# Folding the odd layer's output weights on VectorE instead of GpSimd

## The chip, the cores and the metric

The kernel runs on one core of one Trainium2 chip. The metric is the device time of one execution in microseconds (us). Of the kernel before there are three timed runs: 2422.76, 2427.47 and 2428.58 us, median 2427.47 us. A core has TensorE (PE, matmuls; its weight loads are shown as PEld), VectorE (DVE), ScalarE (ACT), GpSimd (POOL) and SyncE (SP, here it only issues transfers). Each engine runs its own queue in order, and they meet at semaphores.

## What is computed

A two-layer encoder trunk on 800 tokens (528 and 272, 16 of each are meta tokens), model width 1024, feed-forward width 2816, all in float32:

```python
for layer in range(2):
    h = h + 0.5 * swiglu(rms_norm(h), w_gate, w_up, w_down)
    hn = rms_norm(h)
    if layer % 2 == 0: h = h + even_mixer(hn, ...)      # attention and pooling
    else:              h = h + fourier_mixer(hn, w_out)
    h = h + 0.5 * swiglu(rms_norm(h), ...)
y = rms_norm(h)[:, 16:]

def fourier_mixer(h, w_out):                  # the odd layer
    f = fft2(h in 4 groups of 256 channels, over positions and channels).real
    return f @ w_out                          # 1024 x 1024
```

## The kernel before, in words

Every float32 matmul is made of three: each operand is split into a high part (rounded to the matmul's type) and a low part (the rest), and high x high, high x low and low x high are summed. So each block of weights goes through a chain: SP loads it into `raw` (six slots of 512 columns), ACT writes the rounded copy `w_hi`, DVE subtracts it from the source and writes `w_lo`, PE uses both. Six slots (`NS`) hold the units of `w_hi`, `w_lo` and `w_sum` in turn. `weights_to(k)` (L908 on ACT, L1334 on DVE) makes the units up to a few ahead of unit k, always in the same order. On DVE the loop also makes, two units ahead of `w_lo`, those sums of weight blocks that the feed-forward layers need (`weight_sum`, into `w_sum`).

The odd layer's output projection is the loop over eight blocks m of 128 output columns (`for m in range(KD)`, L1296 on ACT, L1998 on DVE, L2451 on PE). Because the real Fourier transform is symmetric, the input is folded into an even and an odd half, and so is the weight: a load of 1152 columns (`w_fourier`, three `raw` slots, so two loads fit) holds 512 columns a, 512 columns b and 128 further columns. Each m has three units: "even" (a + b), "raw" (the 128 columns) and "odd" (b - a); unit WF[m] is the even one. The sums a + b and b - a are written to `w_sum` by `fold` on POOL (L848), one after the other for all m, behind the small copies of the Fourier stage. A fold waits for its load and until PE has freed the slot.

For each m PE does 27 matmuls of 404 columns (12 even, 3 raw, 12 odd) into two of four banks, and before m it waits until the odd result of m - 2 has been added to `h` (`four_added`). DVE for each m: four additions of the even result to `h` (L2005, L2006), two `w_lo` (L1332), four additions of the odd result (L2015, L2016), one more `w_lo`, and three operations that write `xf_lo`, the low part of the next layer's input (L1377), which wait for ACT's `xf_hi` (L949); ACT starts that when the odd additions of m are done. A load of `w_fourier` for m goes into the slots of m - 2, and SP starts it when the last `w_lo` of m - 2 is done:

```python
elif before in LAST_UNIT:
    sp.wait_ge(w_ready, LO_AT[LAST_UNIT[before]])
```

In the same way the first loads of the following feed-forward layer (`gate_up`) wait for the last `w_lo` of m = 6 and m = 7.

Of the kernel before, what the change touches and what calls it, by code (L numbers as in the profile page):

```python
# [8 lines left out]
P = 128  # L9
# [5 lines left out]
KD = D_MODEL // P  # L15
# [116 lines left out]
NS = 6  # L132
# [35 lines left out]
W_UNITS = []  # L168
LOADS = []
# [8 lines left out]
WIN, WOUT, WF = [], [], []  # L178
# [206 lines left out]
def build(nc, x, gains, sinks, ident_in, alibi_in, alibi_end_in, sink_end_in, edges_in, pool_w_in,  # L385
# [6 lines left out]
    def sb(name, shape, dt=f32):  # L392
        return ctx.enter_context(nc.sbuf_tensor(name, shape, dt))
# [8 lines left out]
    def sem(name):  # L402
        return ctx.enter_context(nc.semaphore(name))

    def as32(ap):

        return ap.bitcast(f32)

    h = sb("h", [P, KD, T])
    raw = sb("raw", [P, RING * QUARTER])  # L410
# [18 lines left out]
        ("g0", [P, T], f32), ("g1", [P, T], f32), ("up", [P, T], f32), ("p5", [P, TH], f32)])  # L429
    gate = (g0, g1)  # L430
    (w_sum, _, xf32, _, act32, square_g, sum_sq_g) = scope([
        ("w_sum", [P, NS, QUARTER], f32),
        ("xfh32", [P, 7, KP, TH], f32), ("xf32", [P, 7, KP, TH], f32),
        ("acth32", [P, 7, 2, TH], f32), ("act32", [P, 7, 2, TH], f32),
        ("square_g", [P, T], f32), ("sum_sq_g", [P, T], f32)])

    (_, plain_hi_act, _, plain_lo_act) = scope([
        ("before_ph", [P, WL + 2 * XF], f32), ("plain_hi_act", [P, CMAX, T], f32r),
        ("fill_ph", [P, AC - CMAX * T], f32), ("plain_lo_act", [P, CMAX, T], f32r)])
    (_, plain_act_h32, _, plain_act) = scope([  # L440
        ("before_p32", [P, WL + 2 * XF], f32), ("plain_act_h32", [P, CMAX, T], f32),
        ("fill_p32", [P, AC - CMAX * T], f32), ("plain_act", [P, CMAX, T], f32)])
# [81 lines left out]
    fold_done = sem("fold_done")  # L524
# [6 lines left out]
    unit_done = sem("unit_done")  # L531
# [64 lines left out]
    def loaded(engine, load):  # L596
        engine.wait_ge(raw_full[LOADS[load].place], LOADS[load].full)

    def raw_cols(u):
        at = LOADS[u.of[u.kind]].at + u.at  # L600
        return raw[:, at:at + u.cols]

    def quarter(u, name):
        at = LOADS[u.of[name]].at
        return raw[:, at:at + QUARTER]
# [5 lines left out]
    def w_hi_of(n):  # L611
        cols = W_UNITS[n].cols
        return kept_hi[:, KEPT[n]:KEPT[n] + cols] if n in KEPT else w_hi[:, n % NS, 0:cols]

    def w_lo_of(n):
        cols = W_UNITS[n].cols
        return kept_lo[:, KEPT[n]:KEPT[n] + cols] if n in KEPT else w_lo[:, n % NS, 0:cols]
# [127 lines left out]
    def _(pool):  # L745
# [42 lines left out]
        def network(f, name):  # L788
            first = GU[f][0] + 8
            if f in EARLY:  # L790
                for n in range(1, KD - 2):
                    add_square(f, n)
                low_parts(GU[f][0], GU[f][0] + 1)
                add_square(f, KD - 2)
                low_parts(GU[f][0] + 1, GU[f][0] + 7)
                add_square(f, KD - 1)
                low_parts(GU[f][0] + 7, first)
            else:
                low_parts(GU[f][0], first)
            power(norm_of(name))  # L800
            low_parts(first, DN[f][0])
# [9 lines left out]
        for g, w in enumerate(POOL_WINDOWS):  # L811
            pool.wait_ge(pad_done, 3)
            pool.wait_ge(in_evac, g + 1)
            u = u_pad[:, g, :]
# [19 lines left out]
            a, b = POOL_AT[0], POOL_AT[1] + L_SAMPLE  # L834
# [10 lines left out]
        power(norm_of("mix_1"))  # L845
        pool.wait_ge(yx_zero, 2)

        def fold(m):  # L848

            for n in (WF[m], WF[m] + 2):  # L850
                u = W_UNITS[n]
                loaded(pool, u.of[u.kind])
                pool.wait_ge(unit_done, n - NS + 1)
                at = LOADS[u.of[u.kind]].at
                a, b = raw[:, at:at + 4 * P], raw[:, at + 4 * P:at + 8 * P]
                if u.kind == "even":
                    nc.gpsimd.tensor_tensor(w_sum[:, n % NS, :], a, b, ALU.add).then_inc(fold_done, 1)
                else:
                    nc.gpsimd.tensor_tensor(w_sum[:, n % NS, :], b, a, ALU.subtract).then_inc(fold_done, 1)

        cd = 0
        for kind, g in CD_ORDER:
            if kind == "cd":
                cd += 1
                pool.wait_ge(cd_done, 8 * cd)
                for (dst, src) in ((yx_hi, y_hi), (yx_lo, y_lo)):
                    for s, (rows, _) in enumerate(FT):
# [1 line left out]
                        last = nc.gpsimd.tensor_copy(dst[0:rows, c, g:g + 1],  # L869
                                                     src[0:rows, g % 2, c, GROUP:GROUP + 1])  # L870
                        last.then_inc(yx_done, 1)
        for m in (0, 1):
            fold(m)
        for m in range(KD):

            if 1 <= m < KD - 1:
                fold(m + 1)
        network(3, "ffn2_1")
        for part, n in enumerate(END_TILES):
            pool.wait_ge(end_var, part + 1)  # L880
# [423 lines left out]
    def _(dve):  # L1304
        V = nc.vector
        summed, made = [0], [0]

        def weight_sum(n):

            u, out = W_UNITS[n], w_sum[:, n % NS, :]  # L1310
            if n >= NS:
                dve.wait_ge(unit_done, n - NS + 1)
            for name in {"S1": ("A21", "A22"), "S2": ("A11",), "S4": ("A12",), "S3": ("A21", "A11")}[u.kind]:
                loaded(dve, u.of[name])
            if u.kind == "S1":
                ins = V.tensor_tensor(out, quarter(u, "A21"), quarter(u, "A22"), ALU.add)  # L1316
            elif u.kind == "S2":
                dve.wait_ge(sum_made, SUM_AT[n - 1])
                ins = V.tensor_tensor(out, w_sum[:, (n - 1) % NS, :], quarter(u, "A11"), ALU.subtract)
            elif u.kind == "S4":  # L1320
                dve.wait_ge(sum_made, SUM_AT[n - 1])
                ins = V.tensor_tensor(out, quarter(u, "A12"), w_sum[:, (n - 1) % NS, :], ALU.subtract)
            else:
                ins = V.tensor_tensor(out, quarter(u, "A21"), quarter(u, "A11"), ALU.subtract)
            ins.then_inc(sum_made, 1)

        def weight_lo(n):

            u = W_UNITS[n]
            dve.wait_ge(w_hi_done, HI_AT[n])  # L1330
            source = raw_cols(u) if u.kind[0] != "S" and u.kind not in ("even", "odd") else w_sum[:, n % NS, 0:u.cols]
            V.tensor_tensor(w_lo_of(n), source, as32(w_hi_of(n)), ALU.subtract).then_inc(w_ready, 1)  # L1332

        def weights_to(k, limit=N_UNITS):  # L1334

            while made[0] <= min(k + LO_AHEAD, limit - 1):
                while summed[0] <= min(made[0] - LO_AHEAD + SUM_AHEAD, limit - 1):
                    if W_UNITS[summed[0]].kind[0] == "S":
                        weight_sum(summed[0])
                    summed[0] += 1  # L1340
                if made[0] not in LOW_AT:
                    weight_lo(made[0])
                made[0] += 1
# [185 lines left out]
        def ffn(f, norm_before, norm_after):  # L1529
# [103 lines left out]
            def lead():  # L1633

                n0, n1, J = GU[f][0], GU[f][1], f * FF_TILES
                weights_to(n0)
                late_squares(f, 0, 3)
                t1_sum(f)
                late_squares(f, 3, 6)
                weights_to(n0 + 1)  # L1640
                late_squares(f, 6, KD)
                weights_to(n0 + 2)
                variance(norm_before)
                t2_sum(f)
                weights_to(n0 + 3)
                diagonal(norm_before)
                form_low(f, "T1")

                weights_to(n1)
                less_t2(f, "N4")  # L1650
                weights_to(n1 + 1)
                spread(norm_before)
                plain_gate(0, J)
                weights_to(n1 + 2)
                less_t2(f, "T3")
                product(0, J)
                act_sum(0, J, "T1")
                weights_to(n1 + 3)
                form_low(f, "T2")
                act_form_low(0, "B11")  # L1660
# [337 lines left out]
        for m in range(KD):  # L1998
            even, odd = banks[:, 4 + 2 * (m % 2), :], banks[:, 5 + 2 * (m % 2), :]
# [618 lines left out]
```

## Time and profile before

| | us |
|---|---|
| median of the three runs | 2427.47 |
| the profiled execution's own time | 2429.15 |
| its span (first to last instruction) | 2427.4 |
| the output projection of the odd layer on PE | 1858.85 to 1905.14 |
| PE busy over the span | 2376.9 (98%) |
| DVE busy over the span | 1800.5 (74%) |
| POOL busy over the span | 420.2 (17%) |

All times below are from the start of the span. A row of the timeline is: start, duration, engine, line, operation, out<-in, partitions x elements, count; in brackets the idle time before it and what ended that. A duration runs until the result is visible; the next instruction of the same engine starts a little earlier, so the distance between two starts is what an instruction takes away from its engine.

### The profile page before, as it was taken

The page shows a single profiled execution, that of the slowest core. Times are in us where ns is not written, and L with a number is a line of the kernel's source. Part 1 is how long each engine was busy: PE and PEld are TensorE (multiplying, and loading weights), DVE is VectorE, ACT ScalarE, POOL GpSimd, SP SyncE. Part 2 cuts the span into 40 slices and gives each one's busy share as a digit, 9 for nine tenths or more (in the row PEclk, how much of TensorE's full clock was granted, in tenths as well). Part 3 has the DMA queues.
Part 4 walks back from the last instruction along what each step waited for, and adds up shares of the span by engine and source line. Part 5 has one row for each costly group of instructions (what it writes and reads, how often), then busy time and mean ns, then how long its engine had stood idle before and what let it go on. Part 6 is the DMA issues. An engine that isn't in the chain of part 4 may idle for free.

```text
span 2427.4 us, 37376 instructions
## 1 busy us (share of the span) xinstructions
PE 2376.9 (98%) x13308; PEld 2320.9 (96%) x13308; DVE 1800.5 (74%) x3300; ACT 1271.4 (52%) x2400; POOL 420.2 (17%) x460
## 2 busy tenths in 40 slices
PE   8999999999899999999999999999999999999998
PEld 8999999999579999999998999999999899999997
DVE  7878878653758778778677877877655887887764
ACT  7555555531655655655555565565543565555552
POOL 1111111106002111111112111111102211111110
PEclk9999999999999999999999999999999999999999
DMA  5555555422003555555524555555421455555552
GB/s 154 121 123 123 127 122 122 109 91 74 18 23 74 123 117 127 114 119 129 116 74 96 126 117 122 122 122 122 107 74 40 120 122 122 122 122 127 127 114 72
DMA packets 141880, 260.85 MB, mean 107 GB/s; under 512 B 16128, under 2 KB 25728, under 8 KB 141568
## 3 DMA queue, kind: packets, MB, share of 16 engines
q1 hardware_dynamic: 89856, 164.06, 24.1%
q0 software_dynamic: 51840, 94.39, 23.4%
q8 instruction: 108, 1.77, 0.3%
q14 instruction: 76, 0.62, 0.1%
HBM read 255.25 MB, written 3.15 MB: 106 GB/s over the span
## 4 chain that ended last, share of the span: by engine, by line
PE 91%; DVE 4%; issue 2%; ACT 2%; DMA 1%; POOL 0%; SPq 0%; DVEq 0%; POOLq 0%; ACTq 0%
PE banks L2128 17%; PE banks L2129 17%; PE banks L2127 17%; PE banks L2039 12%; PE banks L2200 7%; PE banks L2201 7%; PE banks L2202 7%; PE banks L2032 3%; PE banks L2146 2%; PE banks L2337 1%; DVE w_lo L1332 1%; PE banks L2315 0%; ACT xf_hi L949 0%; PE banks L2303 0%; PE banks L2075 0%
## 5 line engine op out<-in xcount | busy, mean ns | idle before, releaser
L2127 PE MATMUL banks<-xf_hi,w_hi 128*128 128x400 f32 (+2 forms) x2352 | 804.2, 342 | 7.8 <-issue 4.5
L2128 PE MATMUL banks<-xf_lo,w_hi 128*128 128x400 f32 (+2 forms) x2352 | 805.5, 342 | 0.0
L2129 PE MATMUL banks<-xf_hi,w_lo 128*128 128x400 f32 (+2 forms) x2352 | 803.7, 342 | 0.0
L2127 PEld LDWEIGHTS banks<-xf_hi,w_hi 128*128 128x128 f32 x2352 | 441.2, 188 | 11.0 <-issue 9.1
L2129 PEld LDWEIGHTS banks<-xf_hi,w_lo 128*128 128x128 f32 x2352 | 443.5, 189 | 0.0
L906 ACT ACTIVATE w_hi<-w_sum 128x512 fp32r<-128x512 f32 x480 | 295.4, 626 | 281.9 <-DVE w_sum L1316 133.5
L2128 PEld LDWEIGHTS banks<-xf_lo,w_hi 128*128 128x128 f32 x2352 | 441.4, 188 | 0.3
L776 POOL DMA_DIRECT2D w_lo<-gate_up_dram x264 | 228.6, 868 | 1110.3 <-ACT w_lo L905 1098.6
L905 ACT ACTIVATE w_lo<-raw 128x512 fp32r<-128x512 f32 x360 | 225.6, 627 | 233.5 <-PE banks L2129 127.8
L1332 DVE TENSOR_TENSOR w_lo<-w_sum,w_hi 128x512 fp32r<-128x512 f32 x480 | 333.2, 695 | 8.3 <-ACT w_hi L906 8.2
L906 ACT ACTIVATE w_hi<-raw 128x512 fp32r<-128x512 f32 (+2 forms) x456 | 272.3, 602 | 72.4 <-PE banks L2039 72.4
L2200 PE MATMUL banks<-act_hi,w_hi 128*128 128x400 f32 (+2 forms) x896 | 306.5, 342 | 1.9 <-issue 1.4
L2201 PE MATMUL banks<-act_lo,w_hi 128*128 128x400 f32 (+2 forms) x896 | 305.1, 341 | 0.0
L2202 PE MATMUL banks<-act_hi,w_lo 128*128 128x400 f32 (+2 forms) x896 | 305.0, 340 | 0.0
L1618 DVE SCALAR_TENSOR_TENSOR h<-banks,h 128x400 f32<-128x400 f32 (+4 forms) x624 | 249.2, 445 | 21.4 <-PE banks L2202 20.5
L2200 PEld LDWEIGHTS banks<-act_hi,w_hi 128*128 128x128 f32 x896 | 168.2, 188 | 6.7 <-issue 4.4
L2201 PEld LDWEIGHTS banks<-act_lo,w_hi 128*128 128x128 f32 x896 | 168.2, 188 | 0.0
L2202 PEld LDWEIGHTS banks<-act_hi,w_lo 128*128 128x128 f32 x896 | 168.2, 188 | 0.0
L776 POOL DMA_DIRECT2D w_lo<-down_dram x96 | 82.9, 864 | 387.6 <-ACT w_lo L905 376.1
L1593 DVE TENSOR_TENSOR act_lo<-act,act_hi 128x400 fp32r<-128x400 f32 (+2 forms) x192 | 119.7, 630 | 40.5 <-ACT act_hi L1039 40.5
L1316 DVE TENSOR_TENSOR w_sum<-raw 128x512 f32<-128x512 f32 x116 | 84.3, 727 | 86.4 <-PE banks L2129 86.1
L1135 ACT ACTIVATE up<-banks 128x400 f32<-128x400 f32 (+2 forms) x84 | 42.0, 500 | 176.6 <-PE banks L2129 176.6
(240 smaller groups left out, 3416.0 us busy)
## 6 DMA issues: line engine op xcount, KB each, us to landing
raw<-gate_up_dram SPq DMA_DIRECT2D x352, 256.0 KB, 4.8
w_lo<-gate_up_dram POOLq DMA_DIRECT2D x264, 256.0 KB, 5.9
raw<-down_dram SPq DMA_DIRECT2D x128, 256.0 KB, 4.6
w_lo<-down_dram POOLq DMA_DIRECT2D x96, 256.0 KB, 6.2
raw<-down_rest_dram SPq DMA_DIRECT2D x64, 192.0 KB, 2.4
raw<-w_in_dram SPq DMA_DIRECT2D x20, 256.0 KB, 3.3
raw<-w_fourier_dram SPq DMA_DIRECT2D x8, 576.0 KB, 3.6
raw<-w_out_dram SPq DMA_DIRECT2D x16, 256.0 KB, 3.3
```

Source lines behind the costliest of these rows:

```text
L776: pool.dma_start(w_lo[:, n % NS, 0:u.cols], source(LOADS[u.of[u.kind]].what), accum_op=ALU.add).then_inc(low_made[n % NS], 16)
L905: A.activation(w_lo[:, n % NS, 0:u.cols], source, ACT.Copy, scale=-1.0).then_inc(negative_done, 1)
L906: A.activation(w_hi_of(n), source, ACT.Copy).then_inc(w_hi_done, 1)
L1332: V.tensor_tensor(w_lo_of(n), source, as32(w_hi_of(n)), ALU.subtract).then_inc(w_ready, 1)
L1618: last = V.scalar_tensor_tensor(h[:, m, t:t + n], banks[:, bank, c0:c0 + n], 0.5, h[:, m, t:t + n], ALU.mult, ALU.add)
L2039: ins = M.matmul(banks[:, bank + half, 0:cols], a, b[:, half * cols:(half + 1) * cols], start=first and j == 0, stop=last and j == 2)
L2127: M.matmul(out, a_hi, b_hi, start=fresh and k == 0, stop=False, skip_group_check=True)
L2128: M.matmul(out, a_hi, b_lo, start=False, stop=False, skip_group_check=True)
L2129: ins = M.matmul(out, a_lo, b_hi, start=False, stop=k == KP - 1, skip_group_check=True)
L2200: M.matmul(out, a_hi, b_hi, start=fresh and k == 0, stop=False, skip_group_check=True)
L2201: M.matmul(out, a_hi, b_lo, start=False, stop=False, skip_group_check=True)
L2202: ins = M.matmul(out, a_lo, b_hi, start=False, stop=k == 1, skip_group_check=True)
```

## The change

The two folds of each m leave POOL's queue and are issued by DVE, inside the loop of `weights_to` that already makes the sums of the feed-forward layers: a fold is issued as soon as that loop comes to it, two units ahead of the `w_lo` that DVE makes next. Its waits (the load, the slot) are the same, now in DVE's queue.

```diff
@@ POOL
-        def fold(m):
-            for n in (WF[m], WF[m] + 2):
-                u = W_UNITS[n]
-                loaded(pool, u.of[u.kind])
-                pool.wait_ge(unit_done, n - NS + 1)
-                at = LOADS[u.of[u.kind]].at
-                a, b = raw[:, at:at + 4 * P], raw[:, at + 4 * P:at + 8 * P]
-                if u.kind == "even":
-                    nc.gpsimd.tensor_tensor(w_sum[:, n % NS, :], a, b, ALU.add).then_inc(fold_done, 1)
-                else:
-                    nc.gpsimd.tensor_tensor(w_sum[:, n % NS, :], b, a, ALU.subtract).then_inc(fold_done, 1)
...
-        for m in (0, 1):
-            fold(m)
-        for m in range(KD):
-            if 1 <= m < KD - 1:
-                fold(m + 1)
@@ DVE
+        def fold(n):
+            u = W_UNITS[n]
+            loaded(dve, u.of[u.kind])
+            dve.wait_ge(unit_done, n - NS + 1)
+            at = LOADS[u.of[u.kind]].at
+            a, b = raw[:, at:at + 4 * P], raw[:, at + 4 * P:at + 8 * P]
+            if u.kind == "even":
+                V.tensor_tensor(w_sum[:, n % NS, :], a, b, ALU.add).then_inc(fold_done, 1)
+            else:
+                V.tensor_tensor(w_sum[:, n % NS, :], b, a, ALU.subtract).then_inc(fold_done, 1)
@@ DVE, weights_to
                     if W_UNITS[summed[0]].kind[0] == "S":
                         weight_sum(summed[0])
+                    elif W_UNITS[summed[0]].kind in ("even", "odd"):
+                        fold(summed[0])
                     summed[0] += 1
```

DVE's queue at the start of the projection, from the last operation of the Fourier stage (`px_lo`) to the first addition to `h`, before (L1332 is `w_lo`):

```order
L1995 TENSOR_TENSOR px_lo<-banks,px_hi 66x404 [waits pd_hi]
L1332 TENSOR_TENSOR w_lo<-w_sum,w_hi 128x512 [waits w_hi_done]
L1332 TENSOR_TENSOR w_lo<-raw,w_hi 128x128 [waits w_hi_done]
L1332 TENSOR_TENSOR w_lo<-w_sum,w_hi 128x512 [waits w_hi_done] x2
L1332 TENSOR_TENSOR w_lo<-raw,w_hi 128x128 [waits w_hi_done]
L1332 TENSOR_TENSOR w_lo<-w_sum,w_hi 128x512 [waits w_hi_done]
L2005 TENSOR_TENSOR h<-banks,h 128x265 [waits unit_done]
```

The same place now (L1316 is the fold of an even unit, L1318 of an odd one, L1325 is `w_lo`, L2000 the first addition):

```order
L1990 TENSOR_TENSOR px_lo<-banks,px_hi 66x404 [waits pd_hi]
L1316 TENSOR_TENSOR w_sum<-raw 128x512 [waits unit_done,raw_full0]
L1318 TENSOR_TENSOR w_sum<-raw 128x512 [waits unit_done,raw_full0]
L1325 TENSOR_TENSOR w_lo<-w_sum,w_hi 128x512 [waits w_hi_done]
L1316 TENSOR_TENSOR w_sum<-raw 128x512 [waits unit_done,raw_full3]
L1325 TENSOR_TENSOR w_lo<-raw,w_hi 128x128 [waits w_hi_done]
L1325 TENSOR_TENSOR w_lo<-w_sum,w_hi 128x512 [waits w_hi_done]
L1318 TENSOR_TENSOR w_sum<-raw 128x512 [waits unit_done,raw_full3]
L1325 TENSOR_TENSOR w_lo<-w_sum,w_hi 128x512 [waits w_hi_done]
L1316 TENSOR_TENSOR w_sum<-raw 128x512 [waits unit_done,raw_full0]
L1325 TENSOR_TENSOR w_lo<-raw,w_hi 128x128 [waits w_hi_done]
L1325 TENSOR_TENSOR w_lo<-w_sum,w_hi 128x512 [waits w_hi_done]
```

Five folds now stand between `px_lo` and the first addition to `h`: even and odd of m = 0, even and odd of m = 1, and, as the fifth, the even one of m = 2. The fifth waits for a load (`raw_full0`) that SP starts only when the `w_lo` of the odd unit of m = 0 is done, three rows further up.

Further on, in the loop over m, DVE's queue between the last even addition and the first odd addition of m = 0, now:

```order
L2001 TENSOR_TENSOR h<-banks,h 128x135
L1318 TENSOR_TENSOR w_sum<-raw 128x512 [waits unit_done,raw_full0]
L1325 TENSOR_TENSOR w_lo<-w_sum,w_hi 128x512 [waits w_hi_done]
L1316 TENSOR_TENSOR w_sum<-raw 128x512 [waits unit_done,raw_full3]
L1325 TENSOR_TENSOR w_lo<-raw,w_hi 128x128 [waits w_hi_done]
L2010 TENSOR_TENSOR h<-banks,h 128x265 [waits even_added,unit_done]
```

Before, the two `w_lo` stood there alone. Now the odd fold of m + 2 and the even fold of m + 3 stand beside them, for m = 0 to 4; for m = 5 only the odd fold of m = 7 is left, and then none.

## Rows read from the trace of the kernel before

**Rows 1.** The page: busy time by engine, and the chain that ended last.
```profile
PE 2376.9 (98%) x13308; PEld 2320.9 (96%) x13308; DVE 1800.5 (74%) x3300; ACT 1271.4 (52%) x2400; POOL 420.2 (17%) x460
PE 91%; DVE 4%; issue 2%; ACT 2%; DMA 1%; POOL 0%; SPq 0%; DVEq 0%; POOLq 0%; ACTq 0%
```

**Rows 2.** Chain of waits, in order of time: start, us, what.
```profile
1859.54 3.64 DMA raw<-w_fourier_dram
...
1863.24 1.30 POOL w_sum L857
...
1900.61 6.44 DMA raw<-gate_up_dram
...
1911.79 12.76 PE banks L2146 x72
```

**Rows 3.** Timeline of DVE, one undisturbed turn of m.
```profile
1894.06 0.28 DVE L2016 TENSOR_TENSOR h<-h,banks 128x135 f32<-128x135 f32 x1
1894.27 0.68 DVE L1332 TENSOR_TENSOR w_lo<-w_sum,w_hi 128x512 fp32r<-128x512 f32 x1
1895.72 1.28 DVE L1377 SCALAR_TENSOR_TENSOR xf_lo<-h,gain,xf_hi 128x384 fp32r<-128x384 f32 x3 [0.78 <-ACT xf_hi L949]
1896.92 0.42 DVE L2005 TENSOR_TENSOR h<-banks,h 128x265 f32<-128x265 f32 x1
...
1898.01 0.68 DVE L1332 TENSOR_TENSOR w_lo<-w_sum,w_hi 128x512 fp32r<-128x512 f32 x1
1898.61 0.28 DVE L1332 TENSOR_TENSOR w_lo<-raw,w_hi 128x128 fp32r<-128x128 f32 x1
...
1899.70 0.28 DVE L2016 TENSOR_TENSOR h<-h,banks 128x135 f32<-128x135 f32 x1
1899.90 0.68 DVE L1332 TENSOR_TENSOR w_lo<-w_sum,w_hi 128x512 fp32r<-128x512 f32 x1
```

**Rows 4.** Timeline of DVE, from the Fourier stage to the end of m = 0.
```profile
1857.49 0.57 DVE L1995 TENSOR_TENSOR px_lo<-banks,px_hi 66x404 fp32r<-66x404 f32 x1 [1.86 <-ACT px_hi L1293]
1858.01 0.69 DVE L1332 TENSOR_TENSOR w_lo<-w_sum,w_hi 128x512 fp32r<-128x512 f32 x1
...
1865.84 1.38 DVE L1332 TENSOR_TENSOR w_lo<-raw,w_hi 128x128 fp32r<-128x128 f32 x1
...
1868.03 0.28 DVE L2016 TENSOR_TENSOR h<-h,banks 128x135 f32<-128x135 f32 x1
```

**Rows 5.** Timeline of POOL, the fold beside the stretched `w_lo`.
```profile
1865.77 1.31 POOL L859 TENSOR_TENSOR w_sum<-raw 128x512 f32<-128x512 f32 x1 [1.23 <-PE banks L2032]
```

**Rows 6.** DVE's existing weight sums: count, duration ns min/median/max.
```profile
L1316 DVE TENSOR_TENSOR w_sum<-raw x116: 674/685/2383, 39.3 to 2340.8; 128x512 f32<-128x512 f32 x116
```

**Rows 7.** ACT's first high part of the projection, timeline.
```profile
1857.36 0.62 ACT L906 ACTIVATE w_hi<-w_sum 128x512 fp32r<-128x512 f32 x1
```

**Rows 8.** The eight loads of `w_fourier`, from issue to landing.
```profile
DMA to landing us min/median/max: 3.3/3.6/5.1
```

**Rows 9.** Timeline of PE: starts after waits, and two pairs of neighbours.
```profile
1858.85 0.42 PE L2032 MATMUL banks<-pd_hi,w_hi 128*128 128x404 f32 x1 [1.93 <-DVE w_lo L1332]
...
1860.60 0.54 PE L2032 MATMUL banks<-pd_hi,w_hi 128*128 128x404 f32 x1
1860.94 0.54 PE L2032 MATMUL banks<-pd_lo,w_hi 128*128 128x404 f32 x1
...
1868.20 0.35 PE L2032 MATMUL banks<-pd_hi,w_hi 128*128 128x404 f32 x1
1868.39 0.34 PE L2032 MATMUL banks<-pd_lo,w_hi 128*128 128x404 f32 x1
...
1894.40 0.45 PE L2032 MATMUL banks<-pd_hi,w_hi 128*128 128x404 f32 x1 [1.68 <-DVE h L2016]
```

**Rows 10.** Stretches: PE, PEld, DVE, ACT, POOL busy, granted clock, DMA share, GB/s.
```profile
1860.00:1864.00 4.00, 4.00 (x17) 3.94 (x16) 1.47 (x5) 0.00 (x0) 0.76 (x1) 0.66 0.76 215
1892.00:1896.00 4.00, 2.32 (x13) 1.99 (x13) 3.22 (x7) 1.62 (x4) 2.38 (x2) 1.00 0.01 3
```

## The prediction

> **What bounds the kernel now.** I read the page first. PE is busy for 98% of the span, and the chain that ended last lies on PE for 91% [rows 1]. So a change on DVE or POOL counts only where PE waits for them, or where it makes PE wait. The share over the whole span doesn't tell about the stage of the change, so I went to PE's timeline there. Between 1858.85 and 1905.14 us PE starts after waits: one of 1.93 us for the first `w_lo`, and later ones, such as 1.68 us, for the additions to `h` on DVE [rows 9]. DVE sets the pace in the second half of this stage. The chain of waits agrees: it runs from the load of m = 2 over POOL's fold, then over DVE, then over the first `gate_up` load (6.44 us) to PE at 1911.79 [rows 2]. After that PE goes on.
>
> DVE's timeline gives the pace. Call T(m) the moment when the odd additions of m are done. T(4) = 1894.06 + 0.28 = 1894.34 and T(5) = 1899.70 + 0.28 = 1899.98, a turn of 5.64 us [rows 3]. T(0) = 1868.03 + 0.28 = 1868.31 [rows 4]. So five turns took 31.67 us, 6.33 each: some are longer than 5.64. What makes them longer is seen at 1865.84, where the small `w_lo` of 128 columns took 1.38 us [rows 4], against 0.28 in the undisturbed turn [rows 3]; POOL's fold ran from 1865.77 for 1.31 us beside it [rows 5]. So an operation of DVE that overlaps a fold on POOL can be stretched until the fold ends.
>
> PE itself needs, at 0.19 us from matmul to matmul (1868.20 to 1868.39) [rows 9], 27 x 0.19 = 5.1 us for one m. It is ahead of DVE, but may begin m + 2 only at T(m).
>
> **What the change takes away.** POOL's 16 folds. POOL is busy 17% of the span [rows 1], and nobody gains from its being free: its next work, the transfers of the next layer, waits for ACT's negated copies (`negative_done`), not for a place in the queue. The gain is on DVE: no stretched operations, so a turn costs 5.64 instead of 6.33 us on average; over five turns 31.67 - 28.20 = 3.5 us.
>
> **What it adds, in the steady turns.** A fold on DVE has the shape of the sums that DVE makes already, 685 ns median [rows 6], and takes away from its queue what a `w_lo` of the same shape does: 1898.61 - 1898.01 = 0.60 us [rows 3]. The idle time in a turn is 0.78 us, ahead of `xf_lo` [rows 3], but the new order puts both folds elsewhere, between the even and the odd additions, so they hide behind nothing. A turn becomes 5.64 + 2 x 0.60 = 6.84 us for m = 1 to 4, and 6.24 for m = 5.
>
> Does the load of an even fold come in time? Turn m runs from T(m-1) to T(m), and the even fold in it is that of m + 3. Its load is started when the turn's first `w_lo`, that of the odd unit of m + 1, is done: 1894.27 + 0.68 = 1894.95, so T(m-1) + 0.61 [rows 3]. A load can be folded 1863.24 - 1859.54 = 3.70 us after its issue [rows 2], so at T(m-1) + 4.31. The queue comes to that fold at 1898.61 - 1894.34 + 0.60 = 4.87 us. There are 0.56 us to spare and no wait. PE has freed the slot long before: it begins m + 1 at T(m-1) and needs 12 x 0.19 = 2.3 us for the even unit.
>
> **What it adds, at the start.** Before, `px_lo` began at 1857.49, DVE could go on at 1858.01, and ACT had made its first `w_hi` since 1857.36 [rows 4, 7]. Now, in the order shown: folds of m = 0 at 1858.01 and 1858.61; the first is visible at 1858.70, ACT takes 0.62, so the first `w_lo` begins at 1859.36 instead of 1858.01, and PE 1.35 us later, at 1860.20. The even fold of m = 1 at 1859.96, the `w_lo` of 128 columns at 1860.56 (0.20), the odd `w_lo` of m = 0 at 1860.76, done at 1861.44. Only then does SP start the load of m = 2, at 1861.46 instead of 1859.54 [rows 2]. The odd fold and the even `w_lo` of m = 1 follow until 1862.6, and now DVE stands at the fifth fold, for that load: it can begin at 1861.46 + 3.70 = 1865.16. Behind it in the queue stand the two `w_lo` of m = 1 that remain, of which the last, at 1865.96 to 1866.65, releases the load of m = 3, and the additions of m = 0: even from 1866.56 to 1867.65 (1.09, as from 1896.92 to 1898.01) [rows 3], the odd fold of m = 2, `w_lo` until 1868.85, and then the even fold of m = 3, whose load began at 1866.67 and allows it at 1870.37. That is a second wait, of 1.5 us. Then 0.60 for the fold, 0.20 for the small `w_lo`, 1.09 + 0.08 for the odd additions: T(0) = 1872.34, which is 4.03 us later than before.
>
> **The sum.** T(5) = 1872.34 + 4 x 6.84 + 6.24 = 1905.94 against 1899.98: 5.96 later, of which 4.03 come from the start and 1.93 from the turns (9 folds x 0.60 = 5.4 added, 3.5 of stretching gone). Everything that follows hangs on T(5): the last `w_lo` begins at 1899.90, the `gate_up` load at 1900.61, and PE goes on at 1911.79 [rows 2, 3]; PE's own last m also starts from T(5). So the whole rest moves by 6.0 us. The profiled execution took 2429.15 us with a span of 2427.4; it would take 2435.1, or 0.25% more. The median of the runs, 2427.47, is 1.7 us under that execution, so the forecast is 2427.47 + 6.0 = 2433.5 us.
>
> **Bounds.** A fold on DVE can't be under 0.60, and with the stretched ones in the mean of the existing sums it would be some 0.1 more: 11 folds in the path, +1 us. The loads landed within 3.3 to 5.1 us [rows 8]; at 3.3 the two waits at the start shrink by 0.35 each, which gives 5.3 us. I take 3.70, the load that the chain shows alone. At the end, the `gate_up` load of 6.44 us [rows 2] could land as fast as the median one of `w_fourier`, 3.6, which would give back 2.8: with both, 2.5 us is the low end. The upper end is the first rival.
>
> **Rivals.** First, **the late load**, which ends on the slow side. DVE now waits in its own queue where POOL waited before. If a load can be folded more than 4.26 us after its issue (3.70 + 0.56), every turn stalls, and behind the stalled fold stand the odd additions for which PE waits. At the longest landing, 5.1 (folded 0.07 later, as the 3.64 and 3.70 of rows 2 show), each of four turns grows by 0.9 us and each of the two waits at the start by 1.5: 5.96 + 3.6 + 3.0 = 12.6, so 2440 us. For it: 5.1 happened. Against: the median is 3.6 [rows 8], and only one load is in flight at a time now.
>
> Second, **the gate of TensorE's clock**. PE would be idle 6.84 - 5.1 = 1.7 us in every turn. In the stretch 1860 to 1864, behind the wait of 1.93 us, the granted clock was 0.66, partly the level of 1.2 GHz, and matmuls stood 0.34 us apart [rows 9, 10]. At that level an m takes 27 x 0.34 = 9.2 us, more than a turn, and PE would become the bound: up to 5 x 2.4 = 12 us on top, half of that if it came and went, 2440 to 2445 us. Against: behind the 1.68 us at 1894.40 the clock stayed at 1.00 [rows 10], with PE busy for 2.32 of 4 us. The Trainium skill, "TensorE: Matmul & The Clock Gate", section "HAM oscillation — how this bites in real kernels", says that short bursts between repeated waits can throttle the clock again at each wait; by that rule it would be this rival, and the row at 1894 speaks against it.
>
> Third, **the folds fit** and the lost stretching decides: faster or the same. If the folds found DVE's idle time and the start cost nothing, the 3.5 us above would be won: 2424.0 us, 0.14% less. Against it stand the order and the 0.78 us of idle time [rows 3], too little for 1.2. The Trainium skill, "GPSIMD Engine Reference", section "Engine selection", gives elementwise work on a tile to VectorE, GpSimd being about twice as slow for two inputs. The trace agrees on the price, 1.31 against 0.685 us [rows 5, 6]; by the rule alone the change would win, but it doesn't ask which engine sets the pace.
>
> **Chances and range.** A difference of under 0.3%, about 7.3 us, is what a measurement of this kernel can't tell from no change. The forecast (2430 to 2437) has 0.62, the late load 0.14, the clock 0.06, a shift of under 2.5 us or a gain (the third) 0.18. Slower by over 0.3%, from 2434.8 up: both slow rivals and a quarter of the forecast's own range, 0.36. Faster by over 0.3% would take 7.3 us where at most 3.5 are to be won: 0.03. Within: 0.61. The range goes from 2427.5 to 2440, so it takes in most of both.
>
> **What would show it.** Right: DVE's fold of m = 2 starts some 2.5 us after DVE's instruction before it, released by the load, and the one of m = 3 waits again; T(0) near 1872.3; turns of 6.8 us without stretched operations; POOL without folds; PE idle 1.7 us in each turn at full clock; PE's long run of the next layer from 1917.8 instead of 1911.79. Wrong: turns under 6.4 us, a `w_lo` that begins at 1858.0, or a next layer that starts where it did.

## The result, and the profile after

The changed kernel takes 2432.36 us (median of 8 runs, 2429.55 to 2435.86) against 2426.26 us of the kernel before in the same comparison (8 runs): a ratio of 1.0023, 95% interval 1.0015 to 1.0032, or 5.6 us (3.6 to 7.8). A second comparison of the same two kernels, told below (change_again), gives 1.0016 (1.0007 to 1.0024). The forecast was 2433.5 us, 6.0 us slower.

The profiled execution after took 2434.25 us, with a span of 2432.5. In it `px_lo` begins at 1860.32 and not at 1857.49; these 2.83 us arose ahead of the stage, and nothing shows them to be the change's: over the 14 profiles told here `px_lo` begins between 1854.63 and 1860.32, and earliest in e5_twice, which has all folds on DVE. So I count from `px_lo` from here on: before, T(0) = 10.82 and T(5) = 42.49.

DVE's timeline of the changed kernel at the start, to set beside [rows 4]:

```profile
1860.32 0.57 DVE L1990 TENSOR_TENSOR px_lo<-banks,px_hi 66x404 fp32r<-66x404 f32 x1 [1.87 <-ACT px_hi L1274]
...
1862.19 0.69 DVE L1325 TENSOR_TENSOR w_lo<-w_sum,w_hi 128x512 fp32r<-128x512 f32 x1
...
1867.97 0.69 DVE L1316 TENSOR_TENSOR w_sum<-raw 128x512 f32<-128x512 f32 x1 [2.49 <-DMA raw<-w_fourier_dram]
...
1870.95 0.69 DVE L1318 TENSOR_TENSOR w_sum<-raw 128x512 f32<-128x512 f32 x1 [0.39 <-PE banks L2027]
...
1873.26 0.69 DVE L1316 TENSOR_TENSOR w_sum<-raw 128x512 f32<-128x512 f32 x1 [1.02 <-DMA raw<-w_fourier_dram]
...
1874.96 0.28 DVE L2011 TENSOR_TENSOR h<-h,banks 128x135 f32<-128x135 f32 x1
...
1890.31 1.27 DVE L1372 SCALAR_TENSOR_TENSOR xf_lo<-h,gain,xf_hi 128x384 fp32r<-128x384 f32 x3 [0.78 <-ACT xf_hi L930]
...
1892.60 0.68 DVE L1318 TENSOR_TENSOR w_sum<-raw 128x512 f32<-128x512 f32 x1
1893.20 0.68 DVE L1325 TENSOR_TENSOR w_lo<-w_sum,w_hi 128x512 fp32r<-128x512 f32 x1
1893.80 0.68 DVE L1316 TENSOR_TENSOR w_sum<-raw 128x512 f32<-128x512 f32 x1
1894.41 0.28 DVE L1325 TENSOR_TENSOR w_lo<-raw,w_hi 128x128 fp32r<-128x128 f32 x1
```

The first `w_lo` begins 1.87 us behind `px_lo`, as forecast, and the fifth fold stands 2.49 us in DVE's queue for its load. T(0) = 1875.24, which is 14.92 from `px_lo`. The last five rows belong to a turn like that of [rows 3]: nothing is stretched (the small `w_lo` takes 0.28, not the 1.38 of [rows 4]), but two folds stand in the queue at 0.60 each, and the 0.78 us of idle time ahead of `xf_lo` are still there, unused. The turns for m = 1 to 5 are 6.85, 6.84, 6.85, 6.84 and 6.24 us, and T(5) = 48.54, 6.05 later than before.

PE's timeline of the changed kernel, the starts after waits, which answer to [rows 9]:

```profile
1863.02 0.68 PE L2027 MATMUL banks<-pd_hi,w_hi 128*128 128x404 f32 x1 [3.28 <-DVE w_lo L1325]
1882.14 0.46 PE L2027 MATMUL banks<-pd_hi,w_hi 128*128 128x404 f32 x1 [1.37 <-DVE h L2011]
1888.99 0.45 PE L2027 MATMUL banks<-pd_hi,w_hi 128*128 128x404 f32 x1 [1.62 <-DVE h L2011]
1895.83 0.45 PE L2027 MATMUL banks<-pd_hi,w_hi 128*128 128x404 f32 x1 [1.60 <-DVE h L2011]
...
1919.10 0.58 PE L2141 MATMUL banks<-xf_hi,w_hi 128*128 128x384 f32 x2 [0.79 <-ACT w_hi L887]
```

PE now waits in every turn. But it takes up the next layer after only 0.79 us of waiting, 10.24 us behind T(5); before, that was 11.81 us [rows 2, 3]. So here 1.6 of the 6.05 us came back. The experiments ask whether they belong to the change.

Stretches of the changed kernel, columns as in [rows 10]:

```profile
1863.00:1867.00 4.00, 3.98 (x12) 3.95 (x13) 2.49 (x5) 1.47 (x3) 0.00 (x0) 0.50 0.39 123
1884.00:1888.00 4.00, 3.37 (x19) 3.04 (x17) 4.00 (x12) 0.79 (x2) 0.00 (x0) 1.00 0.35 132
1897.00:1901.00 4.00, 4.00 (x23) 3.74 (x21) 3.84 (x10) 1.48 (x4) 0.00 (x0) 1.00 0.44 150
```

Behind the 3.28 us wait TensorE ran at its lower level, 1.2 GHz (0.50). In the turns, with waits of 1.4 to 1.6 us, it kept 2.4 GHz (1.00).

### The profile page after: what moved, and what is told of

Same layout as the page of the kernel before. It is cut to its first block, busy times and chain, and to the rows that moved or that the text cites. A ratio compares the mean times of both kernels' runs of the same rounds, so it can differ in the third digit from the quotient of the medians.

```text
span 2432.5 us, 37376 instructions
## 1 busy us (share of the span) xinstructions
PE 2379.9 (98%) x13308; PEld 2325.9 (96%) x13308; DVE 1803.2 (74%) x3316; ACT 1271.9 (52%) x2400; POOL 400.4 (16%) x444
## 4 chain that ended last, share of the span: by engine, by line
PE 91%; DVE 4%; issue 2%; ACT 2%; DMA 0%; POOL 0%; SPq 0%; DVEq 0%; POOLq 0%; ACTq 0%
PE banks L2123 17%; PE banks L2122 17%; PE banks L2124 17%; PE banks L2034 12%; PE banks L2195 7%; PE banks L2196 7%; PE banks L2197 7%; PE banks L2027 4%; PE banks L2141 2%; PE banks L2332 1%; ACT xf_hi L930 1%; PE banks L2310 0%; PE banks L2070 0%; PE banks L2298 0%; DVE w_lo L1325 0%
## 5 line engine op out<-in xcount | busy, mean ns | idle before, releaser
L1325 DVE TENSOR_TENSOR w_lo<-w_sum,w_hi 128x512 fp32r<-128x512 f32 x480 | 331.1, 690 | 7.8 <-ACT w_hi L887 7.6
L1588 DVE TENSOR_TENSOR act_lo<-act,act_hi 128x400 fp32r<-128x400 f32 (+2 forms) x192 | 119.5, 629 | 40.5 <-ACT act_hi L1020 40.5
```

## The experiments

Two halves of the change, a doubled cost, two placements of the folds on DVE, two timings of the folds on POOL, two mixtures, and both kernels once more. T(0) and T(5) are from `px_lo`, in the profiled execution; the last column is the ratio to the kernel before in the same comparison, times that kernel's median (2426.3 for the changed kernel, 2428.3 to 2429.7 for the others), with its 95% interval. An experiment's edit is shown in part, its order in DVE's or POOL's queue; "..." marks what is left out.

| | T(0) | turns, m = 1 to 5 | T(5) | ratio | us against before |
|---|---|---|---|---|---|
| before | 10.82 | 5.67 7.79 5.63 6.94 5.64 | 42.49 | 1 | 0 |
| changed | 14.92 | 6.85 6.84 6.85 6.84 6.24 | 48.54 | 1.0023 | +5.6 (3.6 to 7.8) |
| e1_start_pool | 13.06 | 6.84 6.85 6.83 6.86 6.23 | 46.67 | 1.0015 | +3.6 (1.5 to 5.6) |
| e8_start_dve | 11.82 | 7.07 7.77 5.64 7.11 5.63 | 45.04 | 1.0015 | +3.6 (1.5 to 5.8) |
| e5_twice | 15.94 | 8.05 8.05 8.05 8.05 6.84 | 54.98 | 1.0049 | +11.9 (8.7 to 15.3) |
| e2_gap_even | 13.23 | 6.24 6.25 6.24 6.25 6.23 | 44.44 | 0.9995 | -1.2 (-3.4 to 1.0) |
| e2_again | 13.18 | 6.25 6.24 6.26 6.24 6.24 | 44.41 | 1.0002 | +0.5 (-1.7 to 2.4) |
| e3_gap_both | 9.25 | 7.25 5.99 5.98 5.97 5.99 | 40.43 | 0.9989 | -2.7 (-4.9 to -0.5) |
| e4_pool_timed | 10.83 | 5.97 5.96 5.95 5.96 5.96 | 40.63 | 0.9991 | -2.2 (-4.4 to -0.2) |
| e6_pool_idle | 10.81 | 5.67 6.69 6.43 6.43 6.41 | 42.44 | 0.9993 | -1.7 (-3.9 to 0.5) |
| e9_mixed | 9.67 | 6.69 6.43 6.42 6.43 6.42 | 42.06 | 0.9993 | -1.7 (-3.9 to 0.2) |
| e10_split | 11.01 | 6.25 5.80 5.76 5.73 5.73 | 40.28 | 0.9992 | -1.9 (-4.1 to 0.0) |
| change_again | 14.98 | 6.84 6.86 6.85 6.85 6.25 | 48.63 | 1.0016 | +3.9 (1.7 to 5.8) |
| before_again | 10.78 | 5.72 7.77 5.64 7.11 5.64 | 42.66 | one run | 2432.82 (before 2428.51) |

**e1_start_pool and e8_start_dve: the two halves.**

```diff
 # e1: POOL keeps "for m in (0, 1): fold(m)"; DVE, weights_to:
+elif W_UNITS[summed[0]].kind in ("even", "odd") and summed[0] >= WF[2]:
+    fold(summed[0])
...
 # e8: POOL keeps the folds of m = 2 to 7; DVE, weights_to:
+elif W_UNITS[summed[0]].kind in ("even", "odd") and summed[0] < WF[2]:
+    fold(summed[0])
```

> Half of the change: the folds of m = 0 and 1 stay on POOL, the other twelve are on DVE as in the changed kernel. Times are from px_lo, in the scale of the kernel before (px_lo at 1857.49). My theory (the change costs 4 us at the start and 2 in the turns): without the two early folds on DVE the first w_lo begins right behind px_lo, SP starts the load of m = 2 about 2 us earlier than in the changed kernel, DVE waits once for a load, T(0) comes near 1870.4, some 2.1 later than before instead of 4.1; the turns stay at 6.84, T(5) near 1904.0, and the kernel is about 4 us slower than before, 2 less than the changed one. Rival 1 (the turns alone cost it, the start is hidden): T(5) and the time stay where the changed kernel has them, about 6 us slower than before. Rival 2 (all of it is the start): the time is within 2 us of before.

> The other half of e1_start_pool: the folds of m = 0 and 1 on DVE as in the changed kernel, those of m = 2 to 7 on POOL as before. My theory: the load of m = 2 starts 1.9 us later than before, POOL folds it 1.9 later, T(0) at 12.8 us after px_lo instead of 10.82; the turns are those of before (31.7 us for five, with stretched operations); T(5) near 44.4, about 1.9 us slower than before, and together with e1 (4.18 later) the 6.05 of the whole change. Rival (the start is hidden, or the two parts don't add): T(5) within 0.5 us of before, or past 46.

In e1 T(5) came out as my theory said (4.18 later than before), and by T(5) both rivals fell; the time alone, 3.6 us (1.5 to 5.6), leaves out neither clearly. The inside was off: T(0) was 13.06 and not 12.9, and DVE waited twice for a load (3.07 and 1.60 us), not once, since the load of m = 3 still hangs on the `w_lo` behind the waiting fold. In e8 T(0) moved by 1.0, not 1.9: the later folds on POOL missed the small `w_lo` that they stretch in [rows 4], but hit others, and the turns add up to 33.2 against 31.7. So T(5) is 2.55 later, and the halves give 4.18 + 2.55 = 6.73, not 6.05: where POOL's folds fall shifts with the start, so the parts add up only roughly.

**e5_twice: the price of one fold, and the clock.**

```diff
 # DVE, fold(n), for n >= WF[2]
...
+V.tensor_tensor(up[:, 0:4 * P], a, b, ALU.add).then_inc(twice, 1)
```

> The changed kernel, but each fold of m = 2 to 7 is followed on DVE by a second sum of the same shape, which goes to a buffer that nothing reads there. My theory (what a fold costs is 0.60 us of DVE's queue wherever nothing hides it): turns of 6.84 + 1.20 = 8.04 us for m = 1 to 4 and 6.84 for m = 5, T(0) 1.2 later than in the changed kernel, T(5) at 55.1 us after px_lo against 48.54, so about 6.6 us slower than the changed kernel and 12.6 slower than before. It also asks the clock rival harder: PE is idle for 2.9 us in each turn. If that brings TensorE down to 1.2 GHz, an m takes 27 x 0.34 = 9.2 us, the turns are 9.2 or more, and the kernel is 17 us or more slower than before.

The turns are 8.05, within 0.01 of the theory; T(5) is 54.98. The time, 11.9 us over before, leaves 17 us outside its interval. But the clock rival wasn't wholly wrong. PE's timeline of e5_twice, three starts and the matmul behind the second:

```profile
1870.63 0.45 PE L2033 MATMUL banks<-pd_hi,w_hi 128*128 128x404 f32 x1 [1.56 <-DVE h L2016]
...
1878.68 0.71 PE L2033 MATMUL banks<-pd_hi,w_hi 128*128 128x404 f32 x1 [2.81 <-DVE h L2016]
1879.18 0.54 PE L2033 MATMUL banks<-pd_lo,w_hi 128*128 128x404 f32 x1
...
1886.73 0.45 PE L2033 MATMUL banks<-pd_hi,w_hi 128*128 128x404 f32 x1 [1.47 <-DVE h L2016]
```

And its stretches, columns as before:

```profile
1878.60:1882.60 4.00, 3.92 (x14) 3.88 (x15) 3.22 (x10) 2.03 (x5) 0.00 (x0) 0.62 0.47 150
1882.60:1886.70 4.10, 2.66 (x15) 2.32 (x13) 4.10 (x11) 0.63 (x1) 0.00 (x0) 1.00 0.00 1
1886.70:1890.70 4.00, 3.97 (x21) 3.97 (x22) 3.22 (x9) 2.03 (x5) 0.00 (x0) 1.00 0.45 147
```

After a wait of 2.81 us the clock stood at 0.62 in the next 4 us. It recovered within the same m, that m left less time to wait (1.47), and behind this the clock held. The waits alternate so from turn to turn, 2.81 and 2.80 against 1.56, 1.47 and 1.24. It cost nothing, since an m with a slow beginning still took less than DVE's 8.05.

**e2_gap_even, e2_again and e3_gap_both: the same folds, elsewhere in DVE's queue.**

```diff
 # DVE, loop over m. e2: the even folds; e3: both, and m = 0, 1 on POOL
     weights_to(WF[m] + 5)                 # last w_lo of the turn
+    if m + 3 < KD:
+        fold(WF[m + 3])                   # e2 and e3
+        fold(WF[m + 3] + 2)               # e3
     norm_tile(norm_of("ffn2_1"), m)       # xf_lo
```

The folds of m = 2 have no such place before them: the even one (e2), or both (e3), stand behind the even additions of m = 0.

> All folds on DVE, but the even fold of m + 3 stands behind the last w_lo of turn m, where DVE waits 0.78 us for xf_hi, and not in front of the odd additions; the odd fold stays where the changed kernel has it. My theory (what a fold costs is its place in DVE's queue, 0.60 where nothing hides it): the even fold vanishes in the idle time, a turn is 6.24 instead of 6.84, no load is waited for in DVE's queue, T(0) near 1870.7 in the scale of before, T(5) near 1901.9, about 1.9 us slower than before. Rival (a turn is set by something else in the chain load, ACT, w_lo, PE, so the place of a fold doesn't matter): turns of 6.8 and about 6 us slower than before.

> The folds of m = 0 and 1 on POOL, all others on DVE, both folds of a later m in the idle time behind the turn's last w_lo. My theory: T(0) where it was before (1868.1 in the scale of before), a turn of 5.64 plus what the 0.85 us of idle time can't take of 1.20, so 5.99; T(5) near 1898.0, about 2 us faster than before: the folds on DVE then cost less than POOL's stretching did. Rival (any fold on DVE costs its 0.60, since xf_lo and what hangs on it come later too): turns of 6.84 and T(5) near 1902, 2 us slower than before.

> e2_gap_even once more, unchanged: its T(5) was 1.95 us later than before and its median 1.2 us lower, which the steps up to T(5) don't explain. If the difference was chance, this time the median is above that of before, by about 2 us. If something behind T(5) gives about 3 us back, it is below again, and the chain behind T(5) in this second profile shows where, against the first (next layer's PE run 11.7 us behind T(5), 14.34 us for its first 72 matmuls).

The place decides: 6.84 us for a turn with neither fold hidden, 6.24 with one in the idle time, 5.97 to 5.99 with both, each within 0.02 of the sum. DVE's timeline of e3_gap_both behind the odd additions:

```profile
1887.17 0.69 DVE L1342 TENSOR_TENSOR w_lo<-w_sum,w_hi 128x512 fp32r<-128x512 f32 x1
1887.77 0.69 DVE L1333 TENSOR_TENSOR w_sum<-raw 128x512 f32<-128x512 f32 x1
1888.37 0.69 DVE L1335 TENSOR_TENSOR w_sum<-raw 128x512 f32<-128x512 f32 x1
1888.97 1.28 DVE L1387 SCALAR_TENSOR_TENSOR xf_lo<-h,gain,xf_hi 128x384 fp32r<-128x384 f32 x3
```

The idle time is gone, and the two folds cost 0.35 us a turn instead of 1.20. e3's T(0) was 1.3 us earlier than I expected (10.6), which its clock explains: in the 4 us behind PE's first wait, 1.93 us as before, it was 1.00 here and 0.57 before (e9 and e10 below, alike up to T(0), differ in it by as much). Its first turn was 1.3 longer, since the odd fold of m = 3 stands in the queue until PE has freed its slot. So T(5), 40.43 where some 40.5 was expected, is met by two misses that cancel. e2's time doesn't follow its T(5), which is 1.95 later than before: -1.2 and, in the repetition, +0.5 us. Neither chance alone nor a gain of 3 us behind T(5) is shown by that; some 2 us of it stay open.

**e4_pool_timed and e6_pool_idle: the folds stay on POOL, but at chosen moments.**

```diff
 # POOL, fold(m), from m = 3 on
+e4, even: pool.wait_ge(w_ready, LO_AT[WF[m - 1] + 1])     # odd additions begin
+e4, odd:  pool.wait_ge(form_ready, block_at(3, m - 3))    # even additions begin
+e6, odd:  pool.wait_ge(w_ready, LO_AT[WF[m - 1] + 2])     # DVE idles, then xf_lo
```

> The kernel before, all folds on POOL, but from m = 3 on the even fold starts only when DVE starts its odd additions and the odd fold only when DVE starts its even additions, so that POOL's folds lie beside operations that read PSUM and SBUF and not beside a w_lo, which reads SBUF twice. My theory (the 3.5 us that the change takes away were w_lo stretched by POOL's folds): turns of about 6.0 instead of 6.33, T(5) near 1898.3, about 1.7 us faster than before. Rival (a fold on POOL stretches any operation of DVE, or the long turns have another cause): no gain, turns of 6.3 or more, since the additions are stretched instead.

> The kernel before with folds on POOL, timed as in e4_pool_timed, but from m = 3 on the odd fold starts when DVE has finished its last w_lo of a turn, so it lies in DVE's idle time and beside xf_lo. In e4 each turn still had one stretched w_lo on the path (1.00 instead of 0.68, behind the even additions), which made 5.96 of 5.64. My theory: that one goes, turns of 5.64, T(5) at 39.0 us after px_lo against 42.49 before, 3.5 us faster than before. Rival: xf_lo, which like w_lo reads two operands from SBUF, is stretched instead; then turns of 5.9 to 6.4 and between 2 us faster and no gain.

Timelines of DVE and then of POOL in e4_pool_timed, one odd fold beside the even additions:

```profile
1883.30 0.42 DVE L2010 TENSOR_TENSOR h<-banks,h 128x265 f32<-128x265 f32 x1
...
1884.18 0.28 DVE L2011 TENSOR_TENSOR h<-banks,h 128x135 f32<-128x135 f32 x1
1884.39 1.00 DVE L1337 TENSOR_TENSOR w_lo<-w_sum,w_hi 128x512 fp32r<-128x512 f32 x1
```

```profile
1883.55 1.29 POOL L864 TENSOR_TENSOR w_sum<-raw 128x512 f32<-128x512 f32 x1 [2.45 <-DVE xf_lo L1382]
```

The same two in e6_pool_idle, one odd fold beside `xf_lo`:

```profile
1879.60 2.07 DVE L1379 SCALAR_TENSOR_TENSOR xf_lo<-h,gain,xf_hi 128x384 fp32r<-128x384 f32 x3 [0.47 <-ACT xf_hi L951]
```

```profile
1879.30 1.30 POOL L861 TENSOR_TENSOR w_sum<-raw 128x512 f32<-128x512 f32 x1 [0.72 <-DVE w_lo L1334]
```

The additions to `h`, which read PSUM and SBUF, take 0.42 and 0.28 with a fold beside them as without; a `w_lo` that begins while the fold runs takes 1.00 instead of 0.68, and the three `xf_lo` 2.07 instead of 1.28. e4 came out as expected (turns of 5.96). In e6 my theory fell and the rival held: turns of 6.43. The Trainium skill, "SBUF — State Buffer", section "Who interferes with whom", says that a VectorE instruction with two inputs in SBUF contends with a GpSimd instruction that reads SBUF, and that one with at most one such input doesn't, apart from two-port modes, which a `tensor_tensor` like these additions doesn't have. All three rows agree with it; by that rule I should have expected e6's rival, as `xf_lo` reads `h` and `xf_hi` from SBUF.

The kernel before had shown it, too. The row at 1865.84 by which I explained the long turns [rows 4] lies ahead of T(0), in none of the five turns. What is stretched in the two long ones (7.79 and 6.94) is this, in DVE's timeline of the kernel before, and then, in POOL's, the fold beside the first row:

```profile
1875.38 2.30 DVE L1377 SCALAR_TENSOR_TENSOR xf_lo<-h,gain,xf_hi 128x384 fp32r<-128x384 f32 x3
...
1879.30 1.38 DVE L1332 TENSOR_TENSOR w_lo<-raw,w_hi 128x128 fp32r<-128x128 f32 x1
...
1888.78 1.49 DVE L1377 SCALAR_TENSOR_TENSOR xf_lo<-h,gain,xf_hi 128x384 fp32r<-128x384 f32 x3 [0.74 <-ACT xf_hi L949]
...
1891.89 1.36 DVE L1332 TENSOR_TENSOR w_lo<-raw,w_hi 128x128 fp32r<-128x128 f32 x1
```

```profile
1875.70 1.44 POOL L859 TENSOR_TENSOR w_sum<-raw 128x512 f32<-128x512 f32 x1 [0.79 <-PE banks L2032]
```

Against 1.28 and 0.28 that is 1.02, 1.10, 0.21 and 1.08, together 3.4 of the 3.5 us; over a third of it is `xf_lo`'s and not a `w_lo`'s.

**e9_mixed and e10_split: meant to beat both.** Both make the even fold of m = 2 on DVE behind the even additions of m = 0, and its odd one before the odd additions. From m = 3 on e9 has both folds on POOL with e6's times, and e10 the even fold on POOL at e4's time and the odd one on DVE, in its idle time.

> A version meant to beat both: folds of m = 0 and 1 on POOL, the two of m = 2 on DVE behind the even additions of m = 0 (in e3 that gave T(0) at 9.25 instead of 10.82 us after px_lo, since no fold on POOL stretches DVE there), from m = 3 on POOL, timed as in e6_pool_idle. My theory: T(0) 9.3, T(1) 15.0 since DVE no longer stands in its queue for the fold of m = 3, then turns of 5.64: T(5) at 37.5, 5 us faster than before. Rival (PE or the load of m = 3 sets the second turn): T(1) at 16.5 as in e3, T(5) at 39, 3.5 us faster.

> A version meant to beat both: folds of m = 0 and 1 on POOL, the even fold of m = 2 on DVE behind the even additions of m = 0, from m = 3 on the even fold on POOL beside the odd additions (as in e4_pool_timed) and the odd fold on DVE, in its idle time behind the last w_lo of a turn (for m = 2 and 3 in front of the odd additions). My theory: only operations that read both operands from SBUF are stretched by a fold on POOL, so a turn loses 0.3 us of its idle time to a stretched w_lo and 0.6 to a fold, 0.12 more than there is: turns of 5.76; T(0) 9.7 and T(1) 15.9 us after px_lo, T(5) 38.9 against 42.49 before: 3.6 us faster. Rival (PE's slot or a wait for the even fold on POOL sets the turn): turns of 6.0 as in e3 and e4, T(5) near 40, 2.5 us faster.

In e9 my theory fell: T(5) came at 42.06, not at 37.5 or the rival's 39. e9 inherits e6's stretched `xf_lo` in every turn, the first one too (2.31 us), so that T(1), at 16.36, is near the rival's 16.5 but not for the rival's reason. e10 has the shortest turns of all, 5.73 to 5.80 where 5.76 was expected, but its T(0) came 1.3 later than expected, and T(5) at 40.28 instead of 38.9. The expected T(0) was read from e3 and e9, where PE began at full clock; in e10 the clock was 0.57 there, as before, and DVE waited 2.52 us for the first even result (0.95 in e9). The last column can't rank e3, e4 and e10. The intervals of e3 and e4 end below no change, so these two beat both kernels, by about 2 to 3 us against before, but narrowly: of the six placements tried against before they are the only two, with ends at -0.5 and -0.2 us.

**change_again and before_again: what follows T(5).**

> The changed kernel once more, unchanged, for a second profile of what follows T(5): in the first PE took up the next layer 10.24 us behind T(5) after a wait of 0.79 us, in the kernel before 11.81 us behind it after 2.31. If the folds' absence on POOL gives that back (its queue issues the next layer's w_lo transfers), the wait is again under 1 us; if it is chance of an execution, it lies anywhere between 0.8 and 2.5. T(5) again at 48.5 us after px_lo, and about 6 us slower than before.

> The kernel before once more, unchanged, for a second profile: how much of its turns and of what follows T(5) belongs to the kernel and how much to the execution. If the stretching is the kernel's, T(0) is again near 10.8 and T(5) near 42.5 us after px_lo. If the place where the gate_up load keeps ACT waiting is the kernel's, ACT again waits for it after xf_hi (0.71 us in the first profile) and PE takes up the next layer more than 11 us behind T(5). The first 72 matmuls there take 12.8 us at full clock, or about 14.3 if the wait before them brings the clock down, as in four of the experiments.

Up to T(5) both repeat to 0.2 us, stretched operations included (turns of 7.77 and 7.11): that part is the kernel's. What follows is in part the execution's. ACT's timeline in before_again, where the `gate_up` block of the late load comes in:

```profile
1908.48 0.63 ACT L905 ACTIVATE w_lo<-raw 128x512 fp32r<-128x512 f32 x1 [1.28 <-DMA raw<-gate_up_dram]
```

PE's timeline there, the start of the next layer's long run:

```profile
1914.08 0.58 PE L2146 MATMUL banks<-xf_hi,w_hi 128*128 128x384 f32 x2 [3.81 <-issue]
```

And the stretch behind it:

```profile
1914.10:1918.00 3.90, 3.90 (x14) 3.90 (x15) 3.55 (x5) 3.90 (x7) 0.86 (x1) 0.61 1.09 237
```

The chain of waits gives that run 14.33 us for its first 72 matmuls; before, the same 72 took 12.76 [rows 2]. So the same kernel took up the next layer 13.26 us behind T(5) instead of 11.81, and then lost 1.6 more to the clock. In change_again PE waited 1.38 us and started 10.83 behind T(5), so the wait of under 1 us, which would have spoken for the folds' absence on POOL, didn't come again. ACT's wait for the load sorts by the length of the last turn: in the five profiles where it is 5.63 to 5.96 (before, before_again, e4, e8, e10) ACT waits 0.71 to 2.16 us for it, in the nine where it is 5.99 or more it doesn't wait. PE takes up the next layer 11.81 to 13.26 us behind T(5) in the five, and 10.24 to 11.71 in the nine. Among the nine are e6 and e9 (11.06 and 11.16), which have their folds on POOL, so there it isn't the folds' absence. A longer last turn may thus hide that load and give back about 1 us; this is read from 14 profiles, not isolated by an experiment.

## Why the prediction was right

- **What bounds the stage.** Right: DVE's turns set T(m), PE waits for them. In the steady turns every placement of a fold on DVE moved the turn by what DVE's queue says (6.84, 6.24, 5.99).
- **The start, +4.03.** Measured 4.10. The fold of m = 2 waited 2.49 (some 2.5 forecast). The second load wait was 1.02 and not 1.5, because 0.39 had already gone to the odd fold of m = 2, which stood for its slot: PE, at 0.50 of its clock behind the 3.28 us wait, was late. In change_again (0.57 in the same place) that wait isn't there and the load wait is 1.63, with the same T(0). So the load sets T(0), and the lower clock, which I had left out of the start, hides behind it. The T(0) of before, from which the 4.03 are counted, came at a low clock itself (0.57, and 0.60 in before_again); e9 and e10, alike up to T(0), had 1.00 and 0.57 and differ by 1.34 us. What the start would cost against a kernel before at full clock, no profile shows.
- **The turns, 6.84 and 6.24.** Measured to 0.01. The 0.56 us that the load had to spare were enough: no load is waited for behind T(0), so the late load, the first rival, is not seen.
- **The stretching, 3.5 us taken away.** Right in size, and in that POOL's folds are the cause: no stretched operation is left, and e4 and e6 show which operations can be stretched. But the row that I read it from isn't in the five turns, and e4's theory took the stretched ones to be `w_lo`, where over a third of it was `xf_lo`'s.
- **The clock, second rival.** Not seen in the turns of the changed kernel (1.00 in two stretches); e5 shows it coming at 2.8 us of waiting and costing nothing there. The case that the Trainium skill describes in "TensorE: Matmul & The Clock Gate", section "HAM oscillation — how this bites in real kernels", which the prediction names here, has waits that are longer than the matmuls between them. A turn of the changed kernel, with 5.1 us of matmuls by the prediction's sum and some 1.6 of waiting, isn't that case, so "by that rule it would be this rival" went too far.
- **The folds fit, third rival.** Refuted for this order, and shown for another: e3 has the folds in the idle time and is faster than before.
- **Everything hangs on T(5).** The step that was too simple. 6.05 us at T(5) became 4.5 and 5.2 us where PE takes up the next layer (58.78 and 59.46 from `px_lo`, against 54.30 in the first profile of before; against the 55.92 of before_again it would be 2.9 and 3.5). The bound that I had set for it (up to 2.8 back) covers this. The two measured differences, 5.6 and 3.9 us, can't decide between these. That the time came out near 6.0 is in part luck: what follows T(5) differed by 1.45 us between two executions of the kernel before, and no step of the sum has that.
- **What can be told apart.** I had put the limit at 0.3%. The interval, 0.15 to 0.32%, leaves no change out, so a shift of 0.23% could be told.

## What to carry to other kernels

Before moving an operation to the faster engine, look which engine sets the pace and where in its queue the operation lands: the same 0.60 us cost all of itself in front of the work that others wait for, and nearly nothing in the idle time 1.9 us further on (the even fold in e2). A wait moves with its instruction, and everything behind it in the new queue waits too, here even the release of the next load. And if the slower engine only disturbs certain neighbours, starting it beside others can be worth more than moving the work.

## What was not expected of the hardware

- Behind waits of the same length TensorE's clock did different things. Behind the 1.93 us wait at the start of the projection, the same in eight profiles, it was 1.00 over the next 4 us in e1, e3 and e9, and 0.57 to 0.60 in before, before_again, e4, e6 and e10; behind the 3.28 us of the other six it was 0.50 to 0.57 each time. Whether that lies in the kernel or in the execution is open: e1, e3 and e9 have one profile each.
- The same at the next layer, and here it is in part the execution's. Behind waits of 0.79 to 1.93 us (seven profiles) the first 72 matmuls took 12.76 to 12.82 us; behind 2.24 to 3.81 us (seven more) 12.76 and 12.78 in two, 14.33 to 14.38 in five. The kernel before, run twice, is on both sides, 1.6 us apart, and so is e2 (14.34, then 12.78 in e2_again); the waits of the two runs differ as well (2.31 and 3.81, 2.24 and 1.63).
- A fold on POOL is itself longer where DVE was there first: 1.74 us at 1887.45 and 1.70 at 1891.41 in the kernel before, against 1.31 [rows 5]. DVE had begun a `w_lo` 0.12 us ahead of each (1887.33 and 1891.29).
